# The last chunk's gate in two column halves, and who squares, scales and stores the two chunks at the end

## The diff under test

The gate of the last half and chunk 1 is computed in two column halves of 256, `q` = 0 into columns 0 to 255 of its old bank and `q` = 1 into columns 256 to 511 of bank 2. After chunk 0's end, all twelve matmuls that are left of `q` = 0 come first (`gate_half`), then the twelve of `q` = 1. ScalarE takes each half's sigmoid and, between them, the square of (1, 0). For chunk 1 VectorE now does, for each half, multiply, add, square with a sum and the gain. GpSimd takes the gain of (1, 0) from VectorE. Chunk 0 is scaled by ScalarE and stored from ScalarE's queue; chunk 1 is scaled by VectorE and stored from SyncE's queue as before. VectorE does not mean the squares of chunk 0 until it has issued chunk 1's first half.

```diff
@@ -715,9 +728,9 @@
                     sp.wait_ge(mix_psum.sem, mix_psum.at(GROUPS - 1))
                     sp.dma_start(pin[:], p_channels).then_inc(p_in, 16)
                     sp.dma_start(fg[:], final_g.partition_broadcast(P)).then_inc(fg_in, 16)
-                elif kind == "out":
+                elif kind == "out" and args[0] == OC - 1:
                     c, = args
-                    sp.wait_ge(out_full.sem, out_full.at(c))
+                    sp.wait_ge(out_full, 1)
                     sp.dma_start(out[c * P:(c + 1) * P], y_out[:, c]).then_inc(out_done, 16)
             sp.wait_ge(out_done, 16 * OC)
             sp.wait_ge(acs_out, 16)
...
@@ -764,9 +777,10 @@
                     last.then_inc(x_lo.sem, 1)
 
             pool.wait_ge(fg_in, 16)
-            for c in range(OC):
-                pool.wait_ge(x3_sum.sem, x3_sum.at(0, c))
-                pool.tensor_tensor(y_out[:, c, 0:512], x2[:, c, 0:512], fg[:, 0:512], ALU.mult)\
+            for h, c in ((0, 0), (0, 1), (1, 0)):
+                cols = slice(512 * h, 512 * h + 512)
+                pool.wait_ge(x3_sum.sem, x3_sum.at(h, c))
+                pool.tensor_tensor(y_out[:, c, cols], x2[:, c, cols], fg[:, cols], ALU.mult)\
                     .then_inc(first_gain.sem, 1)
 
 
...
@@ -1014,6 +1028,19 @@
                     for c in range(OC):
                         act.activation(up[:, c, 512 * h:512 * h + 512], bank[UP_BANK[h][c]][:], ACT.Copy)\
                             .then_inc(up_out.sem, 1)
+                elif kind == "x3" and args == (1, OC - 1):
+                    h, c = args
+                    for q in range(2):
+                        if q == 0:
+                            act.wait_ge(gate_half, 1)
+                        else:
+                            act.wait_ge(unit_done.sem, unit_done.at("gate", h, 3))
+                        cols = end_cols(q)
+                        act.activation(sg[:, c, cols], bank[(GATE_BANK[h][c], GATE_END_BANK)[q]][:, END_COLS[q]], ACT.Sigmoid,
+                                       scale=rq[:, c:c + 1]).then_inc(ple_end.sem, 1)
+                        if q == 0:
+                            act.wait_ge(x3_sum.sem, x3_sum.at(h, 0))
+                            square(ss3[:, h, 0:1], x2[:, 0, 512 * h:512 * h + 512], x3_squares, h, 0)
                 elif kind == "x3":
                     h, c = args
                     if h == 1 and c == 0:
...
@@ -1023,9 +1050,6 @@
                     act.wait_ge(x2_rms, 1)
                     act.activation(sg[:, c, 512 * h:512 * h + 512], bank[GATE_BANK[h][c]][:], ACT.Sigmoid,
                                    scale=rq[:, c:c + 1]).then_inc(ple_gate.sem, 1)
-                    if (h, c) == (1, 0):
-                        act.wait_ge(x3_sum.sem, x3_sum.at(h, c))
-                        square(ss3[:, h, c:c + 1], x2[:, c, 512 * h:512 * h + 512], x3_squares, h, c)
                 elif kind == "x3_square":
                     h, c = args
                     act.wait_ge(x3_sum.sem, x3_sum.at(h, c))
...
@@ -1034,9 +1058,13 @@
                     c, = args
                     act.wait_ge(x3_meansq.sem, x3_meansq.at(c))
                     act.activation(rr3[:, c:c + 1], ms3[:, c:c + 1], ACT.Sqrt).then_inc(x3_root.sem, 1)
-                    if c == OC - 2:
-                        act.wait_ge(x3_sum.sem, x3_sum.at(1, c + 1))
-                        square(ss3[:, 1, c + 1:c + 2], x2[:, c + 1, 512:1024], x3_squares, 1, c + 1)
+                    if c == OC - 1:
+
+                        act.wait_ge(first_rms, 1)
+                        act.wait_ge(first_gain.sem, first_gain.at(1, 0))
+                        act.activation(y_out[:, 0], y_out[:, 0], ACT.Copy, scale=rq3[:, 0:1]).then_inc(first_out, 1)
+                        act.wait_ge(first_out, 1)
+                        act.dma_start(out[0:P], y_out[:, 0]).then_inc(out_done, 16)
 
 
         @block.vector
...
@@ -1391,6 +1419,27 @@
                     dve.tensor_scalar(ms[:], ms[:], 1.0 / DM, EPS, ALU.mult, ALU.add).then_inc(x2_meansq, 1)
                     dve.wait_ge(x2_root, 1)
                     dve.reciprocal(rq[:], rr[:]).then_inc(x2_rms, 1)
+                elif kind == "x3" and args == (1, OC - 1):
+                    h, c = args
+                    dve.wait_ge(up_out.sem, up_out.at(h, c))
+                    dve.wait_ge(x3_squares.sem, x3_squares.at(0, c))
+                    for q in range(2):
+                        cols = end_cols(q)
+                        if q == 1:
+                            mean_square(0)
+                        dve.wait_ge(ple_end.sem, ple_end.at(q))
+                        link(dve.tensor_tensor(sg[:, c, cols], sg[:, c, cols], up[:, c, cols], ALU.mult))
+                        link(dve.tensor_tensor(x2[:, c, cols], x2[:, c, cols], sg[:, c, cols], ALU.add))
+                        link(dve.scalar_tensor_tensor(sg[:, c, cols], x2[:, c, cols], 1.0, x2[:, c, cols],
+                                                      ALU.mult, ALU.mult, accum_out=ss_end[:, q:q + 1]))
+                        if q == 0:
+                            link(dve.tensor_tensor(ss_rest[:], ss_end[:, 0:1], ss3[:, 0, c:c + 1], ALU.add))
+                            link(dve.tensor_scalar(ss_rest[:], ss_rest[:], 1.0 / DM, EPS, ALU.mult, ALU.add))
+                        else:
+                            dve.scalar_tensor_tensor(ms3[:, c:c + 1], ss_end[:, 1:2], 1.0 / DM, ss_rest[:],
+                                                     ALU.mult, ALU.add).then_inc(x3_meansq.sem, 1)
+                        dve.tensor_tensor(y_out[:, c, cols], x2[:, c, cols], fg[:, cols], ALU.mult)\
+                            .then_inc(last_gain, 1)
                 elif kind == "x3":
                     h, c = args
                     cols = slice(512 * h, 512 * h + 512)
...
@@ -1399,23 +1448,18 @@
                     link(dve.tensor_tensor(sg[:, c, cols], sg[:, c, cols], up[:, c, cols], ALU.mult))
                     dve.tensor_tensor(x2[:, c, cols], x2[:, c, cols], sg[:, c, cols], ALU.add)\
                         .then_inc(x3_sum.sem, 1)
-                    if h == 1:
-                        dve.wait_ge(x3_sum.sem, x3_sum.at(h, c))
-                        dve.tensor_tensor(y_out[:, c, cols], x2[:, c, cols], fg[:, cols], ALU.mult)\
-                            .then_inc(last_gain.sem, 1)
-                    if h == 1 and c == 0:
-                        mean_square(c)
                 elif kind == "out":
                     c, = args
-                    if c == 0:
-                        mean_square(1)
                     one = slice(c, c + 1)
                     dve.wait_ge(x3_root.sem, x3_root.at(c))
+                    if c == 0:
+                        dve.reciprocal(rq3[:, one], rr3[:, one]).then_inc(first_rms, 1)
+                        continue
                     link(dve.reciprocal(rq3[:, one], rr3[:, one]))
-                    dve.wait_ge(first_gain.sem, first_gain.at(c))
-                    dve.wait_ge(last_gain.sem, last_gain.at(c))
+                    dve.wait_ge(first_gain.sem, first_gain.at(0, c))
+                    dve.wait_ge(last_gain, 2)
                     dve.tensor_scalar(y_out[:, c], y_out[:, c], rq3[:, one], None, ALU.mult)\
-                        .then_inc(out_full.sem, 1)
+                        .then_inc(out_full, 1)
 
 
         @block.tensor
...
@@ -1479,13 +1523,15 @@
 
             last_gate = [None]
 
-            def gate_chunk(stage, c):
+            def gate_chunk(stage, c, cols=slice(0, 512)):
                 hi, lo = unit(stage, 2)
                 _, h, k = stage
                 for i in range(2):
                     kt = 2 * k + i
-                    last_gate[0] = three(bank[GATE_BANK[h][c]][:], (h2_hi[:, kt, chunk(c)], h2_lo[:, kt, chunk(c)]),
-                                         (hi[:, i], lo[:, i]), kt == 0, kt == KT - 1)
+                    to = GATE_END_BANK if cols.start else GATE_BANK[h][c]
+                    last_gate[0] = three(bank[to][:, cols],
+                                         (h2_hi[:, kt, chunk(c)], h2_lo[:, kt, chunk(c)]),
+                                         (hi[:, i, cols], lo[:, i, cols]), kt == 0, kt == KT - 1)
 
             def turn_free(stage):
 
...
@@ -1740,12 +1786,16 @@
 
                         gate_chunk(stage, 0)
                         if k < 2:
-                            gate_chunk(stage, 1)
+                            for cols in END_COLS:
+                                gate_chunk(stage, 1, cols)
                             last_gate[0].then_inc(unit_done.sem, 1)
                         elif k == 3:
                             last_gate[0].then_inc(gate_first, 1)
                             for kk in (2, 3):
-                                gate_chunk(("gate", h, kk), 1)
+                                gate_chunk(("gate", h, kk), 1, END_COLS[0])
+                            last_gate[0].then_inc(gate_half, 1)
```

(24 more changed lines are left out.)

## The computation

```python
for i in range(DEPTH):                         # DEPTH = 1
    ...                                        # projections, SSD branch, pooling branch, merge
    x = x + merged @ w_out[i]
    gate = jax.nn.sigmoid(rms_norm(x, ple_norm_g[i]) @ w_ple_gate[i])   # (tokens, 1024) @ (1024, 1024)
    x = x + gate * (p[i] @ w_ple_up[i])
return rms_norm(x, final_g)                    # x * rsqrt(mean(x * x) + EPS) * final_g

def rms_norm(x, g):
    xf = x.astype(jnp.float32)
    y = xf * lax.rsqrt(jnp.mean(xf * xf, axis=-1, keepdims=True) + EPS)
    return (y * g.astype(jnp.float32)).astype(x.dtype)
```

## Where the time went without the edit

| what | value |
|---|---|
| median of 3 runs | 873.74 us (873.51 to 874.18) |
| the profiled execution, its own time | 874.02 us |
| its span on core 0, the slowest | 872.3 us (cores 869.0 to 872.3) |
| PE busy | 847.4 us (97%) |
| DVE busy | 625.1 us (72%) |
| ACT busy | 509.9 us (58%) |
| POOL busy | 294.9 us (34%) |
| chain that ended last | PE 82%, DVE 8%, ACT 3%, DMA 3%, issue 2%, POOL 1% |

### Profiler output for the unedited kernel

The page is one execution under the profiler, slowest core; times in us unless marked ns, Lnnn a source line. Parts: engine busy times, 40 slices in busy tenths (PEclk is TensorE's granted clock), DMA queues, the critical chain, the costliest instruction groups (busy, mean ns, idle before and its releaser), DMA issues.

```text
span 872.3 us, 12954 instructions; the slowest of 8 cores (869.0 to 872.3 us)
## 1 busy us (share of the span) xinstructions
PE 847.4 (97%) x4732; PEld 725.1 (83%) x4732; DVE 625.1 (72%) x1130; ACT 509.9 (58%) x754; POOL 294.9 (34%) x350
## 2 busy tenths in 40 slices
PE   5999999999999999999999999999999999999995
PEld 3878877888877888887887989888998989999884
DVE  4869997556987756987769759747864846766565
ACT  6496656575656676656645664556365435454564
POOL 2647880000320000220136428715951886000001
PEclk9999999999999999999999999999999999999998
DMA  8674547775445685453463643483475345585651
GB/s 273 218 265 150 182 144 231 227 238 211 145 148 171 194 278 180 158 171 125 145 206 106 222 168 121 156 279 93 138 202 191 103 145 169 164 267 186 188 175 73
DMA packets 50895, 157.14 MB, mean 180 GB/s; under 512 B 4848, under 2 KB 13456, under 8 KB 50832
## 3 DMA queue, kind: packets, MB, share of 16 engines
q1 hardware_dynamic: 48480, 148.94, 53.5%
q10 hardware_dynamic: 2352, 7.37, 2.6%
HBM read 144.72 MB, written 11.57 MB: 179 GB/s over the span
## 4 chain that ended last, share of the span: by engine, by line
PE 82%; DVE 8%; ACT 3%; DMA 3%; issue 2%; POOL 1%; SPq 1%; ACTq 0%; DVEq 0%
PE bank L1426 24%; PE bank L1428 24%; PE bank L1427 24%; PE bank L1589 4%; DMA w_again<-in_units 1%; PE bank L1650 1%; DVE conv_out L1185 1%; PE bank L1623 1%; DMA xin<-in_x 1%; DVE m L1255 1%; DVE dtw L1145 1%; POOL w_lo L753 1%; PE bank L1536 1%; PE bank L1641 1%; DMA w_raw<-in_units 0%
## 5 line engine op out<-in xcount | busy, mean ns | idle before, releaser
L1426 PE MATMUL bank<-h_hi,w_hi 128*128 128x512 f32 (+2 forms) x920 | 335.5, 365 | 2.7 <-ACT conv_out L889 2.0
L1428 PE MATMUL bank<-h_hi,w_lo 128*128 128x512 f32 (+2 forms) x920 | 328.9, 357 | 0.0
L1427 PE MATMUL bank<-h_lo,w_hi 128*128 128x512 f32 (+2 forms) x920 | 328.0, 357 | 0.0
L753 POOL TENSOR_TENSOR w_lo<-w_raw,w_hi 128x256 fp32r<-128x256 f32 x288 | 247.2, 892 | 207.8 <-ACT w_hi L799 207.2
L1426 PEld LDWEIGHTS bank<-h_hi,w_hi 128*128 128x128 f32 x920 | 173.7, 189 | 28.4 <-ACT conv_out L889 3.3
L1428 PEld LDWEIGHTS bank<-h_hi,w_lo 128*128 128x128 f32 x920 | 173.5, 189 | 25.9
L1427 PEld LDWEIGHTS bank<-h_lo,w_hi 128*128 128x128 f32 x920 | 173.9, 189 | 22.6
L1185 DVE SCALAR_TENSOR_TENSOR conv_out<-cbuf,par,conv_out 128x512 f32<-128x512 f32 x160 | 127.8, 799 | 63.5 <-ACT conv_out L889 57.7
L799 ACT ACTIVATE w_hi<-w_raw 128x1024 fp32r<-128x1024 f32 x114 | 119.8, 1057 | 71.9 <-DMA w_raw<-in_units 71.4
L762 POOL TENSOR_TENSOR h_lo<-xch,h_hi 128x256 fp32r<-128x256 f32 x48 | 42.5, 904 | 239.2 <-ACT h_hi L834 239.2
L895 ACT ACTIVATE conv_out<-conv_out,par 128x512 f32<-128x512 f32 x80 | 57.8, 722 | 82.9 <-DVE conv_out L1189 82.7
(11 more groups left out here) (237 smaller groups left out, 1262.8 us busy)
## 6 DMA issues: line engine op xcount, KB each, us to landing
w_raw<-in_units SPq DMA_DIRECT2D x114, 512.0 KB, 4.4
w_again<-in_units SPq DMA_DIRECT2D x60, 512.0 KB, 5.1
w_lo<-lo_scratch SPq DMA_DIRECT2D x60, 512.0 KB, 6.2
lo_scratch<-w_lo SPq DMA_DIRECT2D x20, 512.0 KB, 5.9
xch<-in_x_channels SPq DMA_DIRECT2D x12, 512.0 KB, 8.5
xrows<-in_x ACTq DMA_DIRECT2D x12, 512.0 KB, 8.4
m<-acs_scratch SPq DMA_DIRECT2D x8, 512.0 KB, 9.4
xin<-in_x SPq DMA_DIRECT2D x4, 512.0 KB, 6.5
```

The lines of the kernel that those rows point to most:

```text
L753: last = pool.tensor_tensor(w_lo[s][:, part], w_raw[s][:, part], w_hi[s][:, part].bitcast(F32), ALU.subtract)
L1426: pe.matmul(dst, lh, rh, start=start, stop=False)
L1427: pe.matmul(dst, lh, rl, start=False, stop=False)
L1428: return pe.matmul(dst, ll, rh, start=False, stop=stop)
```

## Forecast, written ahead of the run

TensorE was taken to set the time almost to the end, VectorE and the stores the tail; 873.74 + 0.9 (stores leaving together) + 1.1 (GpSimd's gain) = 875.7 us, likeliest 875.6, range 874.0 to 876.4.

## On the chip

About level: a run takes 0.2% more time than it did.

The changed kernel takes 875.87 us (median), beside 873.94 us for the kernel before in the same sessions. The ratio is 1.002, with a 95% interval of 1.0012 to 1.0029: slower by about 1.8 us. The medians count every execution, also a few with a lowered clock on some cores; the ratios leave those out, so they carry the comparison. The profiled execution took 875.9 us, its slowest core 874.2 us (cores 870.8 to 874.2).

The account below looks back on a forecast made before the run.

Parts of the forecast that it names:

- VectorE and the stores set the end, not TensorE's last matmuls: Tail behind the last matmuls: VectorE and stores set the end, which hangs on the first store's issue, not the second.
- GpSimd's gain holds the first add by 1.1 us: Chunk 1's first half: GpSimd's new gain, starting about 862.98 beside VectorE's multiply and add, costs 1.1 us more.
- both stores leave together, 0.9 us late without the contention: Tail: chunk 0's scaling starts only behind VectorE's last gain, so both stores leave at 868.6 instead of 867.7.
- VectorE's own chain: VectorE from 862.93 to about 868.5: two halves 3.5 us, one-column operations 0.9, reciprocals 0.35, scaling 0.75.
- TensorE's extra for the halves is hidden: TensorE's gate halves: their extra time costs nothing, since VectorE is behind TensorE all along.
- The sum of 2.0 us: First store's delay, leaving at 869.7: 0.9 us from both stores leaving together plus 1.1 from GpSimd's gain.
- VectorE keeps its turn ahead of GpSimd: Strongest way to end not slower: only 0.9 us lost, 874.6 us; within 0.2% had chance 0.43.

## Looking back

### Why the prediction was right

The forecast was slower, most likely 875.6 us; measured were 875.87 us, a ratio of 1.0020. Slower by over 0.2% had been given 0.52 and within 0.2% 0.43; the interval of 1.0012 to 1.0029 has room for both, so the runs don't decide between these two. The main cause of the longer time is twofold, and each half was shown by taking it away alone. GpSimd's new gain of (1, 0), the second column half of chunk 0, holds an add on VectorE's path: without that gain the tail (from the end of VectorE's last weight split to the end of the span, mean of eight cores) is 1.07 us shorter (0.09 of it an earlier start) and the kernel at 1.0007 of the kernel before. And chunk 0's store, brought behind chunk 1's, shares the last 2.6 us of transfer with it: with chunk 0 ended early and the same work, the tail is 1.13 us shorter and the kernel at 1.0004. Without the gain and with chunk 0 ended early it is at 0.9996. Since each ratio is known to about 0.1%, it is the tails that show the two halves one by one.

- **That VectorE and the stores set the end, not TensorE's last matmuls.** Right. The end followed the first store's issue by 4.45 us before and 4.48 after, and giving up the halves on TensorE, which ends its last matmul 0.4 us earlier, left the end where it was (14.83 against 14.82 us behind the last weight split).
- **That GpSimd's gain holds the first add by 1.1 us.** Right, with 0.96 us: the add took 1.38 us, and 0.42 with the gain left out. It could be read from the trace before, where GpSimd's gain at 855.73 held an add of 0.69 us to 1.66.
- **That both stores leave together, 0.9 us late without the contention.** The mechanism was right, the size too large. With GpSimd's gain left out the first store leaves at 9.30 instead of 8.84, 0.46 us late, of which 0.17 is a later start. The mis-sized term is VectorE's own chain. From the first multiply of 256 columns to the end of the scaling I came to 5.6 us (862.93 to 868.5); measured without the contention it is 5.15 (860.30 to 865.45 on core 0). The square takes 0.42 and not 0.48; the 0.48 came from an operation that reads its input from PSUM (a `bank`), and the square reads only SBUF. And an operation that needs no result of the one ahead began 0.07 to 0.08 us before that one's recorded end. For the same reason the first multiply began 0.61 us behind the start of the 512-column add ahead of it, where the forecast had 0.72.
- **That TensorE's extra for the halves is hidden.** This step failed. Its reason was that VectorE is behind TensorE all along. It is not: ahead of chunk 0's last multiply VectorE stands idle for ScalarE's sigmoid, and ScalarE for TensorE. The kernel before, core 0:

```profile
859.07 0.19 PEld L1426 LDWEIGHTS bank<-w_hi,h_hi 128*128 128x128 f32 x1 [0.57 <-DVE w_lo L1072]
860.76 0.69 ACT L1024 ACTIVATE sg<-bank,rq 128x512 f32<-128x512 f32 x1 [2.12 <-PE bank L1428]
861.49 0.69 DVE L1399 TENSOR_TENSOR sg<-sg,up 128x512 f32<-128x512 f32 x1 [2.47 <-ACT sg L1024]
```

So what TensorE needs longer up to chunk 0's end delays the tail, unless TensorE has idle time of its own there. On core 0 it has (0.57 us at a weight load, waiting for the last weights), and there VectorE's add of (1, 0) began at 3.19 us behind the last weight split before and at 3.20 after. Averaged over eight cores it began at 3.34 us before, at 3.51 to 3.69 in the four executions with halves, and at 3.33 with the halves undone: 0.26 us later in the changed kernel. A pair of 256-column matmuls takes 0.240 us where one of 512 takes 0.227, and twelve such pairs stand ahead of chunk 0's end, which makes 0.16 us at most. The other 0.1 us is not explained; within one execution the cores differ by 0.5 to 0.8 us in this start.

The sum of 2.0 us stands against 1.5 us in the tails of the profiled executions, which is about 0.96 for GpSimd, 0.26 for the later start behind TensorE, and the rest, 0.29, for VectorE's chain and the stores' order, and against 1.8 us (1.0 to 2.5) in the times. A number so near to the forecast owes something to errors of opposite sign: 0.75 us too much in two terms, and one of 0.26 us that was put at nothing.

What could have made the result milder, that VectorE keeps its turn ahead of GpSimd, did not happen: the multiply that had begun kept its turn, the next operation did not.

What the change was able to give is in the trace as well. With whole matmuls VectorE waits 1.21 us for the last chunk's sigmoid; with halves it doesn't wait. Of this, 0.96 us went to GpSimd's gain, which with whole matmuls passes in that very gap, and 0.27 to the later start. So GpSimd's gain costs something only together with the halves. With whole matmuls there is neither the collision nor the later start, and the tail is still 1.54 us longer than before (14.83 against 13.29), because the wait stands in their place. What both have in common is chunk 0's store: it leaves at 10.68 us with halves and at 10.76 with whole matmuls, where it had left at 8.84.

### What to carry to other kernels

Before an idle gap of VectorE is filled, look at what GpSimd does beside it: work moved to GpSimd is only free in the gap that is about to be closed, and here, out of the gap, a GpSimd gain of 1.39 us held VectorE's next operation with two inputs in SBUF for 0.96 us. Where two last stores leave less than one transfer apart (here 0.34 or 0.86 us, with about 1.3 us of transfer each), it is the first store's issue that sets the end: what is saved on the last piece is lost if the first piece is delayed for it. Here, bringing three small operations of VectorE for chunk 0 forward, and with them its root, scaling and store, took 1.1 us off the tail with no work saved.

### What the hardware showed beyond that

- Two stores of 512 KB on two queues (ScalarE's and SyncE's) moved no faster than two on SyncE's queue alone: about 400 GB/s, 2.6 us for 1.05 MB, in both kernels. With chunk 0 ended early, where the two hardly overlap, each landed 2.7 to 2.8 us after its issue. About 1.3 us of that is the transfer at 400 GB/s, so I estimate that some 1.4 us is fixed. The Trainium skill, "DMA: Bandwidth & Descriptors", section "Anatomy of one DMA — SWDGE (gpsimd) path", gives a fixed cost of about 2.0 us for that path; these stores, from the hardware queues, stayed below it.
- GpSimd's gain of 512 columns took 1.27 us with VectorE idle beside it for all but its last 0.14 us, but 1.39, 1.61 and 2.20 where it met VectorE's operations. The recorded duration contains the wait, on both engines: on all eight cores, before and after, the gain ended 1.13 to 1.17 us behind the end of the VectorE operation that it had met (863.91 to 865.04 on core 0), and the add that waited for it ended 0.54 to 0.56 us behind the gain with 512 columns and 0.27 to 0.29 with 256. With these two numbers such a collision can be priced ahead.
- The table load for the root (1.28 us) is in the chain that ended last of the kernel before, core 0 (start, us, what):

```profile
864.25 1.28 ACT L1036
865.54 0.01 issue
865.55 0.20 ACT rr L1036
865.75 0.70 ACT junk L782 x2
866.45 0.02 issue
866.48 0.17 DVE ms L1056
```

ScalarE's squares behind it ended only 0.04 us after VectorE's last gain (866.45 and 866.41), so the two paths were level. The change took that square from ScalarE, and in the changed kernel the load was off the path: it ended at 866.08, and ScalarE then waited for VectorE until 866.91. It came back, with 0.39 us of VectorE's waiting, when GpSimd's gain was left out and chunk 0 was ended early.
